# One block's experts: GpSimd's share of splitting the down weights, and VectorE's share of the output copies, given to ScalarE and VectorE

**Profiler page.** The page is one execution under the profiler, slowest core; times in us unless marked ns, Lnnn a source line. Parts: engine busy times, 40 slices in busy tenths (PEclk is TensorE's granted clock), DMA queues, the critical chain, the costliest instruction groups (busy, mean ns, idle before and its releaser), DMA issues. The chain is left out here.

```text
span 4135.9 us, 54099 instructions
## 1 busy us (share of the span) xinstructions
PE 3456.1 (84%) x18170; PEld 2553.7 (62%) x18170; DVE 2815.4 (68%) x4480; ACT 1918.3 (46%) x3045; POOL 525.5 (13%) x365
## 2 busy tenths in 40 slices
PE   7993588958872999899669999969989992999994
PEld 3441356846662886467547888759655682788884
DVE  1698665479976227466489999841555647889995
ACT  1100354136653136444147777632554531777774
POOL 0001200035544100100001111110000000111110
PEclk8996789979995999999779999989999995999997
DMA  2100001166525110101359999831100033999996
GB/s 105 44 0 11 7 1 67 68 261 232 227 94 211 49 40 2 46 1 62 143 210 379 382 385 388 307 111 41 28 21 26 1 118 117 350 372 384 384 383 233
DMA packets 122139, 650.35 MB, mean 157 GB/s; under 512 B 14048, under 2 KB 22624, under 8 KB 69984
## 3 DMA queue, kind: packets, MB, share of 16 engines
q1 hardware_dynamic: 101504, 573.48, 35.8%
q0 software_dynamic: 15984, 58.20, 4.9%
q10 hardware_dynamic: 4464, 16.25, 1.0%
HBM read 585.50 MB, written 62.39 MB: 157 GB/s over the span
## 5 line engine op out<-in xcount | busy, mean ns | idle before, releaser
L3186 DVE TENSOR_TENSOR low_ring<-mix,high_ring 128x2048 fp32r<-128x2048 f32 x256 | 576.8, 2285 | 42.3 <-ACT high_ring L3135 42.3
L3135 ACT ACTIVATE high_ring<-mix 128x2048 fp32r<-128x2048 f32 x256 | 477.0, 1931 | 130.8 <-PEq L122 130.8
L3076 PE MATMUL ps<-high_ring,x_high 128*128 128x512 f32 x1024 | 410.4, 401 | 14.2 <-DVE low_ring L3186 7.0
L3077 PE MATMUL ps<-low_ring,x_high 128*128 128x512 f32 x1024 | 401.9, 393 | 0.0
L3078 PE MATMUL ps<-high_ring,x_low 128*128 128x512 f32 x1024 | 401.4, 392 | 0.0
L3186 DVE TENSOR_TENSOR low_ring<-more_raw,high_ring 128x2048 fp32r<-128x2048 f32 x128 | 290.2, 2287 | 29.8 <-ACT high_ring L3135 29.8
L3135 ACT ACTIVATE high_ring<-more_raw 128x2048 fp32r<-128x2048 f32 x128 | 246.2, 1923 | 0.2
L3076 PEld LDWEIGHTS ps<-high_ring,x_high 128*128 128x128 f32 x1024 | 193.5, 189 | 76.9 <-DVE low_ring L3186 19.0
L3078 PEld LDWEIGHTS ps<-high_ring,x_low 128*128 128x128 f32 x1024 | 193.5, 189 | 41.5
L3077 PEld LDWEIGHTS ps<-low_ring,x_high 128*128 128x128 f32 x1024 | 193.8, 189 | 38.1
L3076 PE MATMUL ps<-high_ring,h_high 128*128 128x512 f32 x512 | 205.8, 402 | 0.0
(11 more groups left out here) (466 smaller groups left out, 8146.0 us busy)
## 6 DMA issues: line engine op xcount, KB each, us to landing
mix<-in_expert_units SPq DMA_DIRECT2D x256, 1024.0 KB, 8.0
more_raw<-in_expert_units SPq DMA_DIRECT2D x128, 1024.0 KB, 8.8
raw_experts<-in_expert_units SPq DMA_DIRECT2D x16, 3072.0 KB, 10.7
expert_out<-out ACTq DMA_DIRECT2D x31, 512.0 KB, 2.6
mix<-in_w_turned SPq DMA_DIRECT2D x20, 512.0 KB, 3.8
feats<-residual SPq DMA_DIRECT2D x16, 512.0 KB, 8.2
qk_tail<-in_w_out SPq DMA_DIRECT2D x8, 1024.0 KB, 7.9
mix<-residual SPq DMA_DIRECT2D x16, 512.0 KB, 3.3
```

The lines of the kernel that those rows point to most:

```text
L3076: nc.tensor.matmul(ps[:, bank, :], left_high, high, start=first, stop=False)
L3077: nc.tensor.matmul(ps[:, bank, :], left_high, low, start=False, stop=False)
L3135: nc.scalar.activation(w_high[:, n % RING, :], raw[n % RAW_UNITS], ACT.Copy).then_inc(high_ready, 1)
L3186: nc.vector.tensor_tensor(w_low[:, n % RING, :], raw[n % RAW_UNITS], w_high[:, n % RING, :].bitcast(F32), ALU.subtract).then_inc(low_ready, 1)
```

**Timings so far.**

- time, median of 3 runs: 4128.69 us (4128.48 to 4132.03)
- the profiled execution's own time: 4137.72 us
- its span: 4135.9 us
- busy: TensorE, VectorE, ScalarE, GpSimd: 84%, 68%, 46%, 13% of the span
- mean granted TensorE clock: 0.914
- expert loop of the first block: about 870 to 1230 us of the span

**Reference program.**

```python
D_MODEL, SEQ, N_EXPERTS, EXPERT_FF = 1024, 1024, 16, 256

def hier_moe(h, ...):
    ...                                   # gates: two experts for each token
    for e in range(N_EXPERTS):
        hid = jax.nn.silu(h @ w_gate[e]) * (h @ w_up[e])
        y = y + gates[..., e:e + 1] * (hid @ w_down[e])
    return y
```

**Modification.** ScalarE makes the high part of all the down weights of a block in one instruction of twice the width, and VectorE the low part likewise. ScalarE copies both banks of the output in one instruction, and does so ahead of the high part of the down weights instead of behind it. GpSimd keeps the gather alone, and VectorE's output copy is gone. One count for each of these replaces the former two; TensorE waits for the whole of the split down weights before the first down product and reports once behind the last.

```diff
--- before.py
+++ after.py
...
-            def down_raw(slot, j):
-                return raw[:, bass.ds(slot, 1), 4 * UNIT + j * D:4 * UNIT + (j + 1) * D]
+            def down_raw(slot):
+                return raw[:, bass.ds(slot, 1), 4 * UNIT:4 * UNIT + 2 * D]
+
+            def down_part(parts, half):
+                return parts[:, 2 * half:2 * half + 2, :].rearrange("p (a j) d -> p a (j d)", a=1)
...
@@ gpsimd
-                def low_down(s, half):
-                    slot = slot_of(pool, s)
-                    one = slice(2 * half + 1, 2 * half + 2)
-
-                    pool.wait_ge(down0_high_ready, s + 1)
-
-                    if not isinstance(s, int) or s >= 2:
-                        pool.wait_ge(down_used, 2 * s - 2)
-                    nc.gpsimd.tensor_copy(down_high[:, one, :], down_raw(slot, 1)).then_inc(down1_high_ready, 1)
-                    pool.wait_ge(down1_high_ready, 1)
-                    pool.wait_ge(down1_high_ready, s + 1)
-                    nc.gpsimd.tensor_tensor(down_low[:, one, :], down_raw(slot, 1), down_high[:, one, :].bitcast(F32),
-                                            ALU.subtract).then_inc(down1_low_ready, 1)
-
                 def step(b, half):
                     if there(b + 3):
                         gather(b + 3)
-                    if there(b + 2):
-                        low_down(b + 2, half)
...
@@ tensor, down()
                     if not isinstance(b, int) or b >= 1:
-                        pe.wait_ge(out_by_act, b)
-                        pe.wait_ge(out_by_dve, b)
+                        pe.wait_ge(kept, b)
+                    pe.wait_ge(down_low_ready, b + 2)
                     for j in range(2):
-                        if j == 0:
-                            pe.wait_ge(down0_low_ready, b + 2)
-                        else:
-                            pe.wait_ge(down1_low_ready, b + 2)
...
-                        last.then_inc(down_used, 1)
+                    last.then_inc(down_used, 1)
...
@@ scalar
                 def high_down(s, slot, half):
 
                     if not isinstance(s, int) or s >= 2:
-                        act.wait_ge(down_used, 2 * s - 3)
-                    nc.scalar.activation(down_high[:, 2 * half:2 * half + 1, :], down_raw(slot, 0),
-                                         ACT.Copy).then_inc(down0_high_ready, 1)
+                        act.wait_ge(down_used, s - 1)
+                    nc.scalar.activation(down_part(down_high, half), down_raw(slot), ACT.Copy).then_inc(down_high_ready, 1)
...
                 def keep(b, half):
-                    act.wait_ge(down_used, 2 * b + 2)
+                    act.wait_ge(down_used, b + 1)
 
                     if not isinstance(b, int) or b >= 2:
                         act.wait_ge(stored[half], 8 * (b - half))
-                    nc.scalar.activation(out[:, half, 0:HALF], ps[:, 5, :], ACT.Copy).then_inc(out_by_act, 1)
+                    nc.scalar.activation(out[:, half, :], ps[:, 5:7, :].rearrange("p a b -> p (a b)"),
+                                         ACT.Copy).then_inc(kept, 1)
 
                 def store(b, half):
-                    act.wait_ge(out_by_act, b + 1)
-                    act.wait_ge(out_by_dve, b + 1)
+                    act.wait_ge(kept, b + 1)
                     act.dma_start(A["expert_out"][bass.ds(b * P, P), :], out[:, half, :]).then_inc(stored[half], 16)
...
                     if more:
                         high_x(s, half)
                         high_up(s, slot, 3)
+                    keep(b, half)
+                    if more:
                         high_down(s, slot, half)
-                    keep(b, half)
...
@@ vector
                 def low_down(s, slot, half):
-                    dve.wait_ge(down0_high_ready, s + 1)
-                    nc.vector.tensor_tensor(down_low[:, 2 * half:2 * half + 1, :], down_raw(slot, 0),
-                                            down_high[:, 2 * half:2 * half + 1, :].bitcast(F32),
-                                            ALU.subtract).then_inc(down0_low_ready, 1)
+                    dve.wait_ge(down_high_ready, s + 1)
+                    nc.vector.tensor_tensor(down_part(down_low, half), down_raw(slot),
+                                            down_part(down_high, half).bitcast(F32),
+                                            ALU.subtract).then_inc(down_low_ready, 1)
...
-                def keep(b, half):
-                    dve.wait_ge(down_used, 2 * b + 2)
-
-                    if not isinstance(b, int) or b >= 2:
-                        dve.wait_ge(stored[half], 8 * (b - half))
-                    nc.vector.tensor_copy(out[:, half, HALF:D], ps[:, 6, :]).then_inc(out_by_dve, 1)
...
```

More of the change, by code:

```diff
@@ L2033, in experts_one @@
         with Stage(book, "raw_ready", "x_turned", "x_high_ready", "x_low_ready", "up_high_ready", "up_low_ready",
-                   "up_used", "down0_high_ready", "down1_high_ready", "down0_low_ready", "down1_low_ready", "down_used", "silu_done",
-                   "hid_ready", "hid_turned", "h_high_ready", "h_low_ready", "out_by_act", "out_by_dve", "stored0",
-                   "stored1", "first_ready", "from_ready") as (
+                   "up_used", "down_high_ready", "down_low_ready", "down_used", "silu_done", "hid_ready", "hid_turned",
+                   "h_high_ready", "h_low_ready", "kept", "stored0", "stored1", "cleared", "first_ready",
+                   "from_ready") as (
                 block, raw_ready, x_turned, x_high_ready, x_low_ready, up_high_ready, up_low_ready, up_used,
-                down0_high_ready, down1_high_ready, down0_low_ready, down1_low_ready, down_used, silu_done, hid_ready, hid_turned,
-                h_high_ready, h_low_ready, out_by_act, out_by_dve, stored0, stored1, first_ready, from_ready):
+                down_high_ready, down_low_ready, down_used, silu_done, hid_ready, hid_turned, h_high_ready, h_low_ready,
+                kept, stored0, stored1, cleared, first_ready, from_ready):
             taken_in, raw_in = A["taken_one"], A["raw_in"]
@@ L2070, in _ @@
                                             max_val=BLOCKS)
-                        sp.wait_ge(down0_low_ready, end + 1)
-                        sp.wait_ge(down1_low_ready, end + 1)
+                        sp.wait_ge(down_low_ready, end + 1)
                         sp.dma_start(raw[:, e % RAW_SLOTS, :], A["expert_units_1"][e]).then_inc(raw_in[e % RAW_SLOTS], 16)
@@ L2115, in step @@
                         gather(b + 3)
-                    if there(b + 2):
-                        low_down(b + 2, half)
-                nc.gpsimd.memset(take_from[:, :], 0).then_inc(down1_low_ready, 1)
-                pool.wait_ge(down1_low_ready, 1)
+                nc.gpsimd.memset(take_from[:, :], 0).then_inc(cleared, 1)
+                pool.wait_ge(cleared, 1)
                 gather(0)
                 gather(1)
-                low_down(0, 0)
                 gather(2)
-                low_down(1, 1)
                 steps(pool, step)
@@ L2232, in high_hid @@
                     if not isinstance(b, int) or b >= 1:
-                        act.wait_ge(down_used, 2 * b)
+                        act.wait_ge(down_used, b)
                     nc.scalar.activation(h_high[:, :], ps[:, 4, 0:2 * P], ACT.Copy).then_inc(h_high_ready, 1)
                 def keep(b, half):
-                    act.wait_ge(down_used, 2 * b + 2)
+                    act.wait_ge(down_used, b + 1)
                     if not isinstance(b, int) or b >= 2:
                         act.wait_ge(stored[half], 8 * (b - half))
-                    nc.scalar.activation(out[:, half, 0:HALF], ps[:, 5, :], ACT.Copy).then_inc(out_by_act, 1)
+                    nc.scalar.activation(out[:, half, :], ps[:, 5:7, :].rearrange("p a b -> p (a b)"),
+                                         ACT.Copy).then_inc(kept, 1)
                 def store(b, half):
-                    act.wait_ge(out_by_act, b + 1)
-                    act.wait_ge(out_by_dve, b + 1)
+                    act.wait_ge(kept, b + 1)
                     act.dma_start(A["expert_out"][bass.ds(b * P, P), :], out[:, half, :]).then_inc(stored[half], 16)
@@ L2336, in step @@
                         low_down(s, slot, half)
-                    keep(b, half)
-                nc.vector.memset(silu[:, 0:1], 0.0).then_inc(down0_low_ready, 1)
+                nc.vector.memset(silu[:, 0:1], 0.0).then_inc(down_low_ready, 1)
                 for s in range(2):
```

**Forecast.** VectorE was taken to bound the first block's expert loop at 10.6 us a step, with TensorE's 9.9 the next floor. A step of 10.6 us instead of 11.28 saves 30 x 0.68 = 20 us: 4109 us, range 4096 to 4126.

**Effect.** The kernel needs nearly the same time, 0.3% less.

| | before | after |
|---|---|---|
| median | 4130.22 us (11 runs) | 4117.74 us (11 runs, 4112.37 to 4125.41) |
| ratio to before, 95% interval | | 0.997 [0.9962, 0.9978] |
| span of the profiled execution | 4135.9 us | 4115.5 us |

The kernel is about 12.5 us faster, or 0.3%. In the two traces the last subtraction of up weights starts 15.7 us earlier (1214.8 us before, 1199.1 after), and all but 0.7 us of that arises inside the loop, since the first one starts at 873.2 and 872.5. The rest of the 20 us between the two profiled spans comes later, mostly in the second block, which the change doesn't touch: the profiled execution of before, at 4137.72 us, was itself above its median.

What follows compares the result with a forecast made beforehand.

Steps and rivals of the forecast that it cites:

- VectorE bounds the loop and GpSimd stretches it: First block's expert loop: VectorE, 10.6 of 11.28 us a step, is stretched by GpSimd contention; relief saves 1.22 us.
- The new work of each engine: First block's expert loop, per step: VectorE about 8.6 us, ScalarE 8.8, TensorE 9.9 as the new floor.
- The output copy as a gain: Expert loop: VectorE loses its 0.68 us output copy a step; ScalarE stops waiting for it, 53.1 us in 300.
- The size of the step: First block's expert loop: 10.6 us a step, above TensorE's 9.9 because low parts come late; 20 us less.
- The way to a slower kernel: Expert loop: ScalarE's 3.1 us in series with VectorE's 8.6, 11.7 us a step, kernel 4141 us; slower 0.08.

**Why the kernel became faster, and by less than the forecast.**

The main cause: GpSimd no longer works on the down weights in the first block's expert loop, and so no longer holds up VectorE, on which TensorE waited. With the down weights alone moved to ScalarE and VectorE the kernel took 4117.08 us, with the whole change 4117.74, before 4129 to 4130. TensorE's wait for the low part of the tokens, which VectorE makes, fell from 26.3 to 11.8 us in 300 with the whole change. In the 300 us read, TensorE waited in neither kernel for GpSimd's parts of the down weights, and the moved work only adds to what ScalarE and VectorE have to do; so what is left to explain the gain is that GpSimd is out of VectorE's way. This last step is an argument. With the whole change and useless work put on GpSimd in each step the kernel took 4131.38 us, so GpSimd's work can by itself cost as much as the change gained. But that run's trace has only 4 us of the loss in the loop's steps, since VectorE, by then relieved of its output copy and waiting for the down weights, took up most of the stretching in idle time. It doesn't show that contention in the steps is the whole gain.

**VectorE bounds the loop and GpSimd stretches it: right.** The forecast took the up-weight subtractions' mean of 1521 ns, beside a median of 1216, as contention and credited VectorE with 1.22 us a step. The mean became 1218 ns, with a maximum of 1227 where it had been 3124. In the timeline of before, an up subtraction that started while GpSimd's ran ended 1.08 us after GpSimd's end: held, not slowed in proportion. VectorE's instructions with one input, or one of two, in PSUM took no part: an output copy that ran wholly within GpSimd's subtraction took its usual 0.68 us, and the subtraction of the tokens had a mean of 680 ns before and 684 after. The Trainium skill, page "SBUF — State Buffer", section "Who interferes with whom", has the rule: a VectorE instruction with two inputs in SBUF contends with a GpSimd instruction that reads SBUF, the second to start waits for the first, and a VectorE instruction with one input there doesn't contend. The traces agree in each of the three, with the numbers just given. What the forecast left out is that GpSimd's cast holds VectorE up too: it counted 3.2 us a step for GpSimd, the subtraction alone, and the cast took another 1.5 us on average.

**The new work of each engine: nearly right.** Forecast were 8.6 us a step for VectorE, 8.8 for ScalarE and 9.9 for TensorE as the new floor; the trace after shows 8.8, 8.5 and 9.8.

**The output copy as a gain: wrong.** The forecast counted VectorE's 0.68 us copy, and ScalarE's 53.1 us of waiting for it in 300, among what is saved. With the copies left as before and only the down weights moved, that wait was still 57.4 us and the time that of the whole change; with the copies alone moved, the kernel took 4145.26 us, slower than before. The wait was on an engine that had time to spare. The traces leave room for a small share of the copies in the gain, 0.15 us a step (10.97 us with the down weights alone moved, 10.82 with the whole change), which the medians don't show.

**The size of the step: too small by 0.2 us.** Forecast was 10.6 us, 0.7 above TensorE's floor, all of it laid to VectorE's low parts coming late because ScalarE now copies out the whole output and splits all down weights in one run. Measured was 10.82, so that 30 steps save 13.8 us and not 20. The mis-sized term is that allowance. Late low parts of the tokens cost TensorE 11.8 us in 300, and of the hidden values 2.1, together 0.5 us a step; but 13.9 us, another 0.5 us a step, went to waiting for gathered tokens, which the forecast had left out although the kernel before had 9.8 us of it. With a second tile for the tokens, so that a gather starts a step earlier, this wait vanished, the step took 10.26 us and the kernel 4099.47. That the forecast came as near as 0.2 us is in part luck: it allowed 0.7 us for late low parts, which cost 0.5, and nothing for the gathers, which cost another 0.5.

Why gathers land late can be read from the changed kernel's DMA view, first for 900 to 1100 us, where 11 loads of 3 MB of expert weights are issued, then for 1100 to 1200 us, which has none (issue, count, median us to landing):

```profile
raw_experts<-in_expert_units SPq DMA_DIRECT2D x11, 3072.0 KB, 11.3
taken<-normed,take_from POOLq DMA_INDIRECT x18, 8.4
```

```profile
taken<-normed,take_from POOLq DMA_INDIRECT x9, 4.3
```

A gather takes 8.4 us where weights are loaded and 4.3 where they are not, out of a step of 10.82 of which its single tile is free for only a part. In the first stretch the eleven gathers that started 2 to 5 us behind the start of a load took 8.2 to 9.9 us, and the seven others, started when the load before them had landed, 4.1 to 4.4. The Trainium skill, page "Trainium Kernel Development and Optimization", section "Key Constraints", says that DMAs from the several issuing engines run on the same 16 DMA engines and interleave. The rows fit that, but no run took the weight loads away, so this reason is argued, not shown; that the gathers' lateness costs time is shown.

**The way to a slower kernel: it did not come.** The forecast feared that ScalarE's output copy and down weights stand in series with VectorE's work, at 11.7 us a step. The series is there, as VectorE's 54.3 us of waits in 300 for the down weights; but it lay mostly in time in which TensorE was busy. This is where most of VectorE's 1.8 us a step of saved work went.

**What to carry to other kernels.**

A group of equal instructions whose mean lies well above its median is worth a look at what runs beside it: here two engines that took work "in parallel" held each other up, and taking the helper's work back was the gain. When the bounding engine is relieved, expect the step to stop at the sum of the next engine's floor and its existing waits, and list those waits from the trace before, small ones too: the one for the gathers was the largest left. A long wait on an engine with spare time is not a gain to be counted.

**What the runs showed of the hardware that was not expected.**

That the holding up goes both ways and looks like a full stop: GpSimd's cast of 128x1024 elements took 1.73 us when it started inside a VectorE subtraction and 1.04 at the shortest, and VectorE's 1.2 us subtraction took 2.84 us when it started inside GpSimd's of 3.21. And that half of this change, the output copies alone, came out 16 us slower than the kernel before, with VectorE held up about as long in sum and a granted clock of 0.94 instead of 0.99 in the loop.
